# Weights of the first projections requested in sequence, and the second group's x tiles between keys and values

**Profile.** One profiled execution on the slowest core, in us unless ns is written; L12 is line 12 of the kernel. 1 busy time (PEld: TensorE's weight loads), 2 busy tenths in 40 slices (PEclk: granted clock), 3 DMA queues, 4 the chain that ended last, 5 costly groups with the idle time before them and its releaser, 6 DMA issues.

```text
span 1064.9 us, 17173 instructions; the slowest of 8 cores (1053.9 to 1064.9 us)
## 1 busy us (share of the span) xinstructions
PE 967.0 (91%) x6032; PEld 483.6 (45%) x6032; DVE 473.9 (44%) x854; ACT 398.4 (37%) x648; POOL 212.3 (20%) x166
## 2 busy tenths in 40 slices
PE   2259998889888779999999999999999999999998
PEld 1124444555555644444444544444444444444443
DVE  1127755565566752222225654343434344343433
ACT  3156887565665742222226751111111111111110
POOL 3004224000000013444324453010601060000000
PEclk9979999989999789999999999999999999999999
DMA  9986826658595583110109872040404030000113
GB/s 182 178 146 131 184 68 115 127 109 175 115 159 159 161 139 59 40 40 20 40 14 235 287 159 98 0 80 1 158 1 66 15 119 1 1 1 20 70 70 158
DMA packets 61347, 103.90 MB, mean 98 GB/s; under 512 B 4304, under 2 KB 40272, under 8 KB 61264
## 3 DMA queue, kind: packets, MB, share of 16 engines
q0 software_dynamic: 31856, 32.25, 22.2%
q1 hardware_dynamic: 29408, 70.56, 19.8%
HBM read 122.45 MB, written 12.58 MB: 127 GB/s over the span
## 4 chain that ended last, share of the span: by engine, by line
PE 80%; DMA 7%; ACT 4%; DVE 4%; issue 3%; another core or an unknown queue 1%; POOL 0%; SPq 0%; DVEq 0%; ACTq 0%; POOLq 0%
PE ps_all L661 21%; PE ps_all L645 21%; PE ps_all L550 10%; PE ps_all L623 5%; PE ps_all L509 4%; PE ps_all L429 4%; DMA arena<-w_ada 3%; DMA arena<-x 3%; PE ps_all L595 3%; PE ps_all L592 3%; PE ps_all L433 2%; PE ps_all L470 2%; ACT arena L743 2%; PE ps_all L571 1%; PE ps_all L534 1%
## 5 line engine op out<-in xcount | busy, mean ns | idle before, releaser
L645 PE MATMUL ps_all<-arena 128*128 128x512 bf16 x1024 | 223.6, 379 | 0.0
L661 PE MATMUL ps_all<-arena 128*128 128x512 bf16 x1024 | 223.5, 379 | 0.0
L813 ACT ACTIVATE arena<-ps_all 128x512 f32<-128x512 f32 x128 | 76.3, 597 | 336.1 <-PE ps_all L645 334.4
L661 PEld LDWEIGHTS ps_all<-arena 128*128 128x128 bf16 x1024 | 100.4, 98 | 120.7
L645 PEld LDWEIGHTS ps_all<-arena 128*128 128x128 bf16 x1024 | 100.0, 98 | 120.5
L1059 DVE SCALAR_TENSOR_TENSOR arena<-ps_all,arena 128x512 bf16<-128x512 f32 x128 | 88.4, 691 | 139.9 <-ACT arena L813 139.9
L1075 DVE TENSOR_TENSOR arena<-ps_all,arena 128x512 f32<-128x512 f32 x128 | 88.5, 692 | 121.3 <-PE ps_all L661 121.3
L550 PE MATMUL ps_all<-arena 128*128 128x512 bf16 x512 | 116.3, 380 | 0.0
L1159 POOL TENSOR_TENSOR arena<-arena 128x1024 bf16<-128x1024 f32 x32 | 75.2, 2362 | 117.0 <-PE ps_all L661 73.4
L743 ACT ACTIVATE arena<-ps_all 128x1280 bf16<-128x1280 f32 (+1 forms) x64 | 77.4, 1210 | 47.6 <-PE ps_all L470 42.7
L429 PE MATMUL ps_all<-arena 128*128 128x512 bf16 (+1 forms) x288 | 69.1, 386 | 18.0 <-DMA arena<-w_in 15.0
(11 more groups left out here) (110 smaller groups left out, 995.9 us busy)
## 6 DMA issues: line engine op xcount, KB each, us to landing
arena<-x SPq DMA_DIRECT2D x50, 512.0 KB, 8.0
arena<-w SPq DMA_DIRECT2D x32, 512.0 KB, 3.8
arena<-w_ada POOLq DMA_DIRECT2D x12, 1024.0 KB, 13.3
arena<-w POOLq DMA_DIRECT2D x32, 256.0 KB, 9.5
out<-arena SPq DMA_DIRECT2D x16, 512.0 KB, 2.7
arena<-w_in POOLq DMA_DIRECT2D x14, 512.0 KB, 24.9
scr_rows<-arena SPq DMA_DIRECT2D x32, 128.0 KB, 2.7
arena<-scr_rows SPq DMA_DIRECT2D x16, 256.0 KB, 2.9
```

The lines of the kernel that those rows point to most:

```text
L645: ins = e.matmul(bank(n % 4), lhsT=W1q[qt % 2][:, kc, fc * 128:(fc + 1) * 128], rhs=h2T[:, kc, tb * 512:(tb + 1) * 512], start=(kc == 0), ...
L661: ins = e.matmul(bank(4 + n % 4), lhsT=aTq[i % 2][:, fc, tl * 128:(tl + 1) * 128], rhs=W2q[qt % 2][:, fc, hc], start=(fc == 0), stop=(fc = ...
L813: e.activation(out=sqf[n % 2], in_=bank(n % 4), func=AF.Square).then_inc(s_sqf)
```

**Starting point.**

- median of 3 runs: 1070.56 us (1070.12 to 1073.34)
- the profiled execution, its own time: 1066.59 us
- its span, slowest core: 1064.9 us (cores 1053.9 to 1064.9)
- TensorE busy: 967.0 us, 91%
- VectorE, ScalarE, GpSimd busy: 473.9, 398.4, 212.3 us
- chain that ended last: PE 80%, DMA 7%, ACT 4%, DVE 4%, issue 3%

**Computes.**

```python
mod = silu(c) @ W_ada + b_ada          # shift1, scale1, gate1, shift2, scale2, gate2
h   = rmsnorm(x, norm1_w) * (1 + scale1) + shift1
q, k, v, u, g_a, g_b = split(h @ W_in + b_in)
y_na = neighbourhood_attention(rmsnorm(q), rmsnorm(k), v, rpb) @ w_na_out
y_fn = real(fft2(u, ortho)) @ w_fn_out + b_fn_out
x = x + gate1 * ((sigmoid(g_a) * y_na + sigmoid(g_b) * y_fn) @ w_o)
h2 = rmsnorm(x, norm2_w) * (1 + scale2) + shift2
x = x + gate2 * (square(relu(h2 @ w_mlp_in)) @ w_mlp_out)
```

**Modification.** The first group's steps become q0 to q3, k0 to k3, v0 to v3. Its successor's x tiles (4 to 7) are squared, scaled and transposed at fixed steps of the first group, the transposes ahead of v0; the fold in the second group starts three projections later. GpSimd asks for the q weights when the third piece of W_ada is in, for k when the first half of q is in, for v when x tile 6 is in, and for the fold's weights when v is in. SyncE asks for x tiles from the fifth on when k is in.

```diff
@@ -34,10 +34,10 @@
 
 
     qkv = [(kind, idx) for idx in range(4) for kind in "qkv"]
-    fold = [x for i in range(8) for x in (qkv[i], ("w", i))] + [("b", 0)] + qkv[8:]
+    fold = qkv[:3] + [x for i in range(8) for x in (qkv[3 + i], ("w", i))] + [("b", 0)] + qkv[11:]
     last = ["q0", "k0", "v0", "q1", "k1", "v1", "q2", "k2", "m0", "q3", "k3", "v2", "K0", "K1", "V0", "K2", "K3", "m1",
             "V1", "v3"]
-    groups = [["q0", "q1", "q2", "k0", "q3", "k1", "v0", "k2", "v1", "k3", "v2", "v3"],
+    groups = [[kind + str(idx) for kind in "qkv" for idx in range(4)],
               [kind + str(idx) for kind, idx in fold], [kind + str(idx) for kind, idx in qkv], last]
     order = [(g, name) for g, names in enumerate(groups) for name in names]
     base = [[g for g, _ in order].index(i) for i in range(4)]
@@ -57,7 +57,7 @@
         return max(1, next(i for i, u in enumerate(at) if u >= min(t, at[-1])))
 
     halo = next(i for i, (_, name) in enumerate(order) if name == "K0")
-    due = [(q, at[base[q // 2]] - 2 - 5 * (1 - q % 2)) for q in range(2, 8)] + [(8, at[halo] - 2), (9, at[-1] - 2), (10, at[-1] + 3)]
+    due = [(q, at[base[q // 2]] - 2 - 5 * (1 - q % 2)) for q in range(4, 8)] + [(8, at[halo] - 2), (9, at[-1] - 2), (10, at[-1] + 3)]
     for q, t in due:
         put(ahead(t - 8.5), "S", 2 * q)
         put(ahead(t - 7.5), "S", 2 * q + 1)
@@ -66,6 +66,14 @@
         if q <= 8:
             put(ahead(t - 2.6), "B", q, 0)
             put(ahead(t), "B", q, 1)
+
+    for q in (2, 3):
+        put(2 * q + 1, "S", 2 * q)
+        put(2 * q + 1, "S", 2 * q + 1)
+        put(2 * q + 2, "L", q)
+        put(2 * q + 2, "D", q)
+        put(8, "B", q, 0)
+        put(8, "B", q, 1)
     for h in range(8):
         put(base[2] - 3 + 3 * h, "E", h)
     steps = [("B", 0, 0), ("B", 0, 1), ("B", 1, 0), ("B", 1, 1)]
@@ -1077,10 +1085,16 @@
         def pool_program(e):
             for nb in range(4):
                 e.dma_start(out=wada_buf[nb], in_=wada_v[:, :, nb * 512:(nb + 1) * 512]).then_inc(s_wa[nb], 16)
+
+            e.wait_ge(s_wa[2], 16)
             for i in range(2):
                 e.dma_start(out=Wqkv[0][:, :, 256 * i:256 * i + 256],
                             in_=win_v[:, :, 256 * i:256 * i + 256]).then_inc(s_win["qr"[i]], 16)
             for i, kind in ((1, "k"), (2, "v")):
+                if kind == "k":
+                    e.wait_ge(s_win["q"], 16)
+                else:
+                    e.wait_ge(s_x[2], 32)
                 for hf in range(2):
                     ks = slice(4 * hf, 4 * hf + 4)
                     e.dma_start(out=Wqkv[i][:, ks, :], in_=win_v[:, ks, i * 512:(i + 1) * 512]).then_inc(s_win[kind], 16)
@@ -1092,8 +1106,8 @@
             for s in STEPS:
                 if s[0] == "P":
                     p = s[1]
-                    if p == 4:
-                        e.wait_ge(s_pj, 4)
+                    if p == 8:
+                        e.wait_ge(s_win["v"], 32)
                         for hf in range(2):
                             gs = slice(2 * hf, 2 * hf + 2)
                             e.dma_start(out=wuT[:, gs, :], in_=wuT_v[:, gs, :]).then_inc(s_win["w"], 16)
@@ -1185,7 +1199,7 @@
 
             for n in range(18):
                 if n == 4:
-                    e.wait_ge(s_wa[3], 16)
+                    e.wait_ge(s_win["k"], 32)
                 x_in(n)
             e.dma_start(out=gate1_bc, in_=bada_d[:, 2048:3072].partition_broadcast(128)).then_inc(s_gbc, 16)
             e.dma_start(out=gate2_bc, in_=bada_d[:, 5120:6144].partition_broadcast(128)).then_inc(s_gbc, 16)
```

**Estimate beforehand.** Transfers, not TensorE, were taken to set the pace in the first 90 us. The first group would end at about 82 to 83 against 88.90, so 1070.56 - 6 = 1064.6 us, range 1059 to 1071.

**After the run.** The edit cost 0.55% of the run time.

The changed kernel took 1076.75 us (median of 5 runs) beside 1073.34 us for the kernel before (5 runs, those of the table above among them); the ratio is 1.0055, with a 95% interval of 1.0037 to 1.0073. One of the five executions of each kernel was in a slower state (1238.38 and 1135.55 us) and is left out of the ratio; the medians of the other four, 1076.38 and 1071.95 us, differ by 4.4 us. By the ratio the change costs about 5.9 us (0.55%; 4.0 to 7.8 us by the interval), where 6 us faster were forecast.

What follows compares the result with a forecast made beforehand.

Steps and rivals of the forecast that it cites:

- k earlier: First group: k, asked for when q lands, is there at about 54 us, some 14 us earlier than 68.44.
- x normalised and transposed by 69: Second group's x tiles: asked for at 54 us, there at 62 to 64, normalised and transposed by about 69.
- v at 73: First group's v weights: asked for at about 62 us, landing 9 us later or, beside x tiles, at 73.
- The rival's mechanism: Four handovers between requests leave DMA engines unfed, each 3 us longer: values at 85 to 95, about 1076 us; chance 0.14.
- The last step: Rest of the kernel: it follows TensorE (80% of the chain of waits), so the first group's 6 us reach the end.

**Why the prediction was wrong.**

It forecast 1064.6 us by four steps: k would come 14 us earlier; the next x tiles, asked for behind k, would be transposed by 69 us; v would land by 73 and the first group end at 82 to 83; the 6 us gained would reach the end.

**The main cause.** The change moved k forward and the second group's x tiles back, and put the x path, which had been hidden, on the path that sets the end. In the kernel before, TensorE waited for k until 67.8 us (means over eight cores); by then the x tiles were squared (53.9 to 63.6), and from there nine projections and the remaining transposes ran to the second group in 21.1 us without a wait of over 0.15 us on any core. In the changed kernel k is there at 56.2, 11.6 us earlier, but the x tiles are squared from 60.3 on, 6.4 us later, and from k to the second group it takes 34.0 us, 12.9 more, with one projection fewer: TensorE waits 12.0 to 13.5 us there on every core, nearly all of it for ScalarE and VectorE, which are at work on the x tiles and the keys. The gain is spent, and the second group starts 1.3 us later than before (one execution each; such a start repeats to about 1 us).

**k earlier: right.** 54 was forecast, 56.2 measured (54.0 to 58.0 by core); the gain of 14 us was 11.6.

**x normalised and transposed by 69: this step failed, by 13 us.** On the slowest core the tiles landed at 61.9 to 65.7, near the forecast of 62 to 64, and the first transposes ran at 68.70, but the last batch only at 81.87 to 82.88. The sum gave the path behind the last landing about 5 us (64 to 69); it took 17.2. It left out that the path shares ScalarE and VectorE with the keys, and that all transposes go through one PSUM bank (a piece of the memory that TensorE writes its results to). On that path ScalarE squares four tiles (1.3 us each) between the normalisings of the keys (about 2 us each), VectorE evicts the first transposes only behind the last step of k1 (ready at 69.31, evicted at 73.66), and the four batches share one bank, so that each waits for the eviction of the one before (1.36 us, with a scaling of 1.41 us in between). From the first square of these tiles to the first value it took 20.8 us. With v asked for without waiting for x it took 20.9 us, though v's weights were in some 20 us ahead of the values (the kernel was then 1.07% slower than the one before), and with all requests as before 20.8 us (1.16% slower). With only the first transposes and their eviction, and the scaling of the last two tiles, moved ahead it took 19.1 us, the second group started 1.6 us earlier, and the kernel was 0.28% slower (0.07 to 0.49%) instead of 0.55% (0.37 to 0.73%).

The order of VectorE's list shows in the row: an eviction that was ready waited 4.35 us for an instruction that was not. The Trainium skill, page "PSUM — Partial Sum Buffer", section "Engine vs sequencer instructions", states that the queues of ScalarE and VectorE are strict FIFO; the trace agrees, with these 4.35 us.

**v at 73: also too early.** It was in by 74.3 to 80.3 us on the eight cores. A pair of pieces was counted at 9 us; v, asked for at 64.96 on the slowest core beside further x tiles, took about 14. This second limit lies 2.5 to 5.7 us ahead of the first value: with the transposes moved between the values, the first value waited for v's weights and started 2.7 us earlier, and the second group did not start earlier at all.

**Moving the values alone is not enough.** With v asked for behind k and the x work behind v, the values started 12.3 us earlier than in the changed kernel, and the second group at 90.0 us against 90.2; the kernel was 0.58% slower than the one before. The second group waits for the x path, 17.6 us from its first square there; both orders tried that get weights earlier by asking for x later pay on that path.

**The rival's mechanism does not carry the loss.** The prediction's way to a slower kernel was DMA engines left unfed at the handovers, at about 1076 us. The time is nearly that, and the DMA share did fall (from 1.06 to 0.81 in 40 to 60 us); the weights of k took 11.7 us from request to start on the slowest core and those of v 14, counted at 9 each. But the values did not wait for v, and with all requests made at the start as before, under the new list of steps, the kernel was slower still, by 1.16%. Under this list the requests in sequence gain some 0.6%. That the rival's 1076 us is so near is luck.

**A term left out.** The later place of the fold in the second group was given no price. With it put back alone, the time from the second group to the attention was 93.6 us, as before (93.5), instead of 95.4 on the cores of the changed kernel whose granted clock stayed at 1.00; so the place costs 1.9 us. The ratio fell from 1.0055 to 1.0032, with overlapping intervals.

**The sum, and what stays open.** At the first attention scores the changed kernel is 3.8 us behind: 1.3 from the first group, 1.9 from the fold's place, and 0.6 from a granted clock of 0.81 in two short stretches on four of the eight cores (1.2 us on each of these). The measured loss is 5.9 us (4.0 to 7.8). Against the forecast, 6 us faster, the first group accounts for some 7 to 8 of the 12 us between: it was to end about 6 us earlier and ended 1.3 later. The last step, that a gain in the first group reaches the end, was not put to the test, since there was no gain. The remaining 2.1 us of the loss stay open. In the profiled execution 1.8 us lie in the output projection, again from the clock of 0.81 on the same four cores (3.2 to 3.9 us on each); no profile of another kernel shows that clock, and whether the change brings it on was not tested. The six other kernels too are 0.3 to 2.1 us slower by their ratios than they are behind at the first scores, so a part may lie in the one profile of the kernel before, whose execution (1066.59 us) was faster than any of the five that the changed kernel was compared with. Not tried were the requests in sequence under the old list of steps, and an order in which x comes before k and k still comes early.

**What to carry to other kernels.**

When transfers are put in another order, follow each input's whole path to its consumer, through every engine that touches it, and not only its landing; an input whose path was hidden beneath another wait has a price as soon as that wait is gone. In lists that each engine walks in order, an early step that waits delays ready ones behind it, so a forecast for a reordered list has to be made engine by engine. Work set ahead of something else in a chain of single-buffered hand-overs costs its full latency: here four batches through one bank took 14 us, of which under 4 us were transposes.

**What the runs showed of the hardware.**

The x tiles landed in 5.7 us (median of the 18 of the first 130 us), against 9.6 before, where those of the second group shared the engines with the weights of q, k and v.

TensorE's granted clock fell behind stretches in which it did little: on the slowest core of the changed kernel it was 1.00 in 40 to 60 us and 0.78 on average in 60 to 80, a mixture of the levels of 2.4 and 1.2 GHz; between 69.31 and 75.17 it ran nothing. The transposes behind that gap took 1.01 us a batch instead of 0.61, and in several kernels the first value took up to 3.62 us instead of 1.89: a gap costs some more after it has ended.

A granted clock between these levels showed in one profile and on one die alone. Core 0 and then core 4 of the changed kernel, behind the start of the second group and in the output projection:

```profile
91.00:97.00 6.00, 5.91 (x25) 2.55 (x24) 2.11 (x3) 2.43 (x6) 0.98 (x1) 0.85 0.07 8
91.00:97.00 6.00, 6.00 (x30) 2.67 (x29) 2.72 (x5) 3.04 (x8) 1.56 (x1) 1.00 0.02 2
...
555.00:630.00 75.00, 74.51 (x406) 36.79 (x413) 39.59 (x75) 47.28 (x84) 29.02 (x25) 0.94 0.70 197
555.00:630.00 75.00, 75.00 (x432) 37.46 (x431) 42.49 (x80) 50.27 (x89) 34.21 (x28) 1.00 0.77 209
```

Cores 0 to 3 had stretches of 4 to 11 us at 0.81 within these windows and near 134 and 635 us, and cores 4 to 7 none. From 640 to 1050 us all eight cores, busy with matmuls, kept 1.00 in every profile here.
